# Stick-breaking attention: four units per gather, in pairs of query tiles

### Which function is being tuned?

```python
def block(args):
    i, qi = args
    z = jnp.einsum('bhqd,bhkd->bhqk', qi, kh).astype(jnp.float32) * scale
    q_pos = i * QBLK + jnp.arange(QBLK)
    strict = key_pos[None, :] < q_pos[:, None]
    log_1mb = jnp.where(strict, jax.nn.log_sigmoid(-z), 0.0)
    after = lax.cumsum(log_1mb, axis=3, reverse=True) - log_1mb
    a = jnp.where(strict, jnp.exp(jax.nn.log_sigmoid(z) + after), 0.0)
    return jnp.einsum('bhqk,bhkd->bhqd', a.astype(vh.dtype), vh)
```

### What does the change do?

Units are ordered by pairs of query tiles: for each chunk come the first tile's two sides, then the second tile's two sides. The gather runs in every second step, for four units at once (both tiles, both sides); one matmul moves the weights of both tiles, 256 columns, over one load of values. In the diagonal chunk the second tile has one block of keys more, which is gathered by itself. The copy-out takes both tiles at once. Kept weights get eight slots instead of six, and the gather runs eight units behind the scores instead of six.

```diff
-        for i in range(tiles):
-            for c in range(i // per, -1, -1):
-                keys = (i % per + 1) * P if c == i // per else BANK
-                for side in range(2):
-                    units.append((pair, i, c, side, keys, c == i // per, c == 0))
+        for first in range(0, tiles, 2):
+            for c in range(first // per, -1, -1):
+                for i in (first, first + 1):
+                    keys = (i % per + 1) * P if c == i // per else BANK
+                    for side in range(2):
+                        units.append((pair, i, c, side, keys, c == i // per, c == 0))
...
-    SLOTS, W_SLOTS, T_SLOTS, LEFTS = 4, 8, 6, 4
+    SLOTS, W_SLOTS, T_SLOTS, LEFTS = 4, 8, 8, 4
...
-    T_AT, AV_AT, OUT_AT = 4, 6, 7
+    T_AT, AV_AT, OUT_AT = 4, 8, 9
...
+        def gathered(n):
+            return n // 4 + 1
...
                 def gather_values(n):
                     pair, i, c, _, keys, head_of_tile, end_of_tile = units[n]
-                    wait_copies(pe, n)
+                    wait_copies(pe, n + 2)
+                    at = i // 2 % 2
                     if head_of_tile:
                         if i % per == 0:
                             pe.wait_ge(loads.v_loaded[c], 16 * (pair + 1))
-                        wait_past(pe, o_out, pair * tiles + i - 1)
+                        wait_past(pe, o_out, (pair * tiles + i) // 2 - 1)
                     blocks = keys // P
                     for b in range(blocks):
                         for side in range(2):
                             cut = slice(side * head_dim, (side + 1) * head_dim)
-                            last = nc.tensor.matmul(o_ps[cut, i % 2, 0:P], loads.values(pair, c)[:, b, cut], weight_t[:, (n + side) % T_SLOTS, b],
-                                                    start=head_of_tile and b == 0, stop=end_of_tile and b == blocks - 1)
+                            of = (n + side) % T_SLOTS
+                            last = nc.tensor.matmul(o_ps[cut, at, 0:2 * P], loads.values(pair, c)[:, b, cut],
+                                                    weight_t[:, of:of + 3:2, b].rearrange("p i a q -> p i (a q)"),
+                                                    start=head_of_tile and b == 0, stop=end_of_tile and not head_of_tile and b == blocks - 1)
+                    if head_of_tile:
+                        for side in range(2):
+                            cut = slice(side * head_dim, (side + 1) * head_dim)
+                            last = nc.tensor.matmul(o_ps[cut, at, P:2 * P], loads.values(pair, c)[:, blocks, cut],
+                                                    weight_t[:, (n + 2 + side) % T_SLOTS, blocks], start=False, stop=end_of_tile)
                     last.then_inc(av_done, 1)
...
-                    if n >= AV_AT:
+                    if n >= AV_AT and n % 4 == 0:
                         gather_values(n - AV_AT)
...
                 def copy_turned(n):
                     act.wait_ge(t_done, n // 2 + 1)
                     if n >= T_SLOTS:
-                        act.wait_ge(av_done, past(n - T_SLOTS))
+                        act.wait_ge(av_done, gathered(n - T_SLOTS))
...
-                    act.wait_ge(av_done, past(n))
-                    nc.scalar.copy(yb_t[:, pair, i * P:(i + 1) * P], o_ps[:, i % 2, 0:P]).then_inc(o_out, 1)
+                    act.wait_ge(av_done, gathered(n))
+                    nc.scalar.copy(yb_t[:, pair, i * P:(i + 2) * P], o_ps[:, i // 2 % 2, 0:2 * P]).then_inc(o_out, 1)
...
-                    if w >= 0 and w % 2 == 1 and units[w][6]:
+                    if w >= 0 and w % 4 == 0 and units[w][6]:
                         put_out(w)
...
                     if not head_of_tile:
-                        dve.wait_ge(scanned, n - 1)
+                        dve.wait_ge(scanned, n - 3)
```

More of the change, by code:

```diff
@@ L712, in _ @@
                     if pair:
-                        sp.wait_ge(av_done, past(pair * per_pair - 1))
+                        sp.wait_ge(av_done, gathered(pair * per_pair - 1))
                     if pair == 1:
@@ L730, in _ @@
                     for c in range(chunks - 1, 0, -1):
-                        sp.wait_ge(av_done, past(last_of[(pair, tiles - 1, c)]))
+                        sp.wait_ge(av_done, gathered(last_of[(pair, tiles - 1, c)]))
                         loads.load_v(sp, v, pair + 1, c)
```

### What does the profiler show before the change?

The page is one execution under the profiler, slowest core; times in us unless marked ns, Lnnn a source line. Parts: engine busy times, 40 slices in busy tenths (PEclk is TensorE's granted clock), DMA queues, the critical chain, the costliest instruction groups (busy, mean ns, idle before and its releaser), DMA issues. The chain is left out here.

```text
span 2549.8 us, 46180 instructions
## 1 busy us (share of the span) xinstructions
PE 2434.1 (95%) x15689; PEld 2022.7 (79%) x15691; DVE 1435.7 (56%) x1843; ACT 1186.3 (47%) x2115; POOL 547.7 (21%) x654
## 2 busy tenths in 40 slices
PE   9999999999999999999999999799999999999992
PEld 7888888777777788887888888688877888888881
DVE  5221344598898844444343434758888755565654
ACT  5221211387787611233232321447777645465643
POOL 1000011377777400000000000112222211112112
PEclk9999999999999999999999999899999999999996
DMA  7443322314210143422232322549999766586758
GB/s 264 149 149 116 108 87 112 100 35 171 77 40 17 56 152 103 190 69 91 95 113 90 113 84 85 193 152 386 388 376 367 257 229 204 195 289 204 277 176 306
DMA packets 146481, 424.77 MB, mean 167 GB/s; under 512 B 22602, under 2 KB 31306, under 8 KB 145328
## 3 DMA queue, kind: packets, MB, share of 16 engines
q1 hardware_dynamic: 131952, 387.93, 41.4%
q0 software_dynamic: 14400, 35.05, 5.7%
HBM read 339.65 MB, written 100.66 MB: 173 GB/s over the span
## 5 line engine op out<-in xcount | busy, mean ns | idle before, releaser
L1897 DVE TENSOR_TENSOR moe_w_lo<-moe_w_lo_raw,moe_w_hi (+1 forms) x256 | 298.9, 1221 | 62.7 <-ACT moe_w_hi L1893 56.3
L702 POOL TENSOR_TENSOR stick_weight<-stick_left 128x512 f32<-128x512 f32 (+3 forms) x320 | 288.4, 911 | 85.3 <-DVE stick_left L836 69.5
L1893 ACT CAST moe_w_hi<-moe_w_lo_raw (+1 forms) x256 | 256.1, 1052 | 51.1 <-DMA moe_w_lo_raw<-in_w 27.1
L836 DVE TENSOR_TENSOR_SCAN stick_left<-stick_z_ps,stick_left,stick_any_row 128x512 f32<-128x512 f32 x192 | 236.2, 1271 | 27.1 <-ACT stick_z_ps L797 25.4
L797 ACT ACTIVATE stick_z_ps<-stick_z_ps 128x512 f32<-128x512 f32 (+3 forms) x320 | 168.6, 537 | 61.1 <-PE stick_z_ps L745 44.8
L75 PE MATMUL exp_g_ps<-moe_w_hi,exp_x_hi 128*128 x376 | 151.2, 402 | 10.8 <-DVE exp_x_lo L2427 10.5
L805 ACT COPY stick_weight_t<-stick_t_ps 128x512 f32<-128x512 f32 (+3 forms) x320 | 152.1, 531 | 12.5 <-PE stick_t_ps L763 11.2
L75 PE MATMUL proj_z_ps<-proj_w_hi,proj_h_hi 128*128 128x512 f32 x384 | 151.8, 395 | 2.5 <-DVE proj_h_lo L409 2.5
L2451 DVE TENSOR_TENSOR moe_w_lo<-moe_w_lo_raw,moe_w_hi 128x1024 f32 (+1 forms) x128 | 148.1, 1220 | 8.7 <-ACT moe_w_hi L2407 8.7
L75 PE MATMUL exp_y_ps<-moe_w_hi,exp_h_hi 128*128 128x512 f32 x376 | 150.4, 400 | 2.3 <-DVE exp_h_lo L2447 2.3
L77 PE MATMUL proj_z_ps<-proj_w_hi,proj_h_lo 128*128 128x512 f32 x384 | 150.1, 391 | 0.0
(11 more groups left out here) (317 smaller groups left out, 5643.7 us busy)
## 6 DMA issues: line engine op xcount, KB each, us to landing
moe_w_lo_raw<-in_w SPq DMA_DIRECT2D x384, 512.0 KB, 12.8
proj_w_lo_raw<-in_w_in SPq DMA_DIRECT2D x40, 256.0 KB, 6.3
proj_xs<-in_x SPq DMA_DIRECT2D x16, 512.0 KB, 4.6
qt_scratch<-proj_qk_out SPq DMA_DIRECT2D x16, 512.0 KB, 2.8
kt_scratch<-proj_qk_out SPq DMA_DIRECT2D x16, 512.0 KB, 2.8
mix_q<-qt_scratch SPq DMA_DIRECT2D x16, 512.0 KB, 5.3
mix_out_xs<-in_x SPq DMA_DIRECT2D x16, 512.0 KB, 4.5
x_scratch<-mix_out_xs SPq DMA_DIRECT2D x16, 512.0 KB, 3.0
```

Of the source, the lines that this page charges most:

```text
L702: nc.gpsimd.tensor_tensor(weight[:, n % W_SLOTS, 0:keys], row[:, c * BANK + 1:c * BANK + keys + 1], row[:, c * BANK:c * BANK + keys], ALU. ...
L836: nc.vector.tensor_tensor_scan(row[:, c * BANK:c * BANK + keys][:, ::-1], back, any_row[:, 0:keys], start, ALU.mult, ALU.bypass).then_inc( ...
L1893: nc.scalar.copy(self.w13_hi[:, self.w13_at(e, i)], self.w13_raw[:, self.w13_at(e, i)]).then_inc(self.w13_cut, 1)
L1897: ops.tensor_tensor(self.w13_lo[:, self.w13_at(e, i)], self.w13_raw[:, self.w13_at(e, i)], as_f32(self.w13_hi[:, self.w13_at(e, i)]), ALU. ...
```

### How fast was the old version?

| what | us |
|---|---|
| median of three runs (2551.84 to 2555.11) | 2552.19 |
| the profiled execution's own time | 2551.48 |
| its span | 2549.8 |
| VectorE's first scan in the attention stage starts at | 486.6 |
| the stage's last copy-out of a tile starts at | 863.3 |
| TensorE busy of 80 us, from 600 to 680 | 78.14 |
| VectorE, ScalarE, GpSimd busy in the same 80 us | 72.03, 65.48, 62.81 |

### What was predicted before the run?

TensorE was taken to set the attention stage's pace, about level with VectorE. Stalls of 0.35 us against 0.16 saved gave +11 us over full groups; partly hidden in score-slot waits, the sum was put at +9 us: 2561 us, range 2543 to 2579.

### Did it help?

New time over old: 1.0065, so slower.

The changed kernel takes 2568.84 us (2567.34 to 2569.76), beside 2552.02 us for the kernel before in the same comparison: a ratio of 1.0065, 95% interval 1.0048 to 1.0082. It is slower by 16.8 us.

The account below looks back on a forecast made before the run.

Parts of the forecast that it names:

- Value loads are not what the gather pays for: TensorE's gather is paced by columns; only one tail, about 0.16 us of 1.03, goes per four units, at most 13 us.
- Transposes would wait for copies: Every second set of transposes waits for ScalarE's PSUM copy: TensorE stalls about 0.35 us or more per full group, against 0.16 saved.
- Nearly nothing for the shorter ones: Net loss of +0.2 us falls on some 56 full groups, 11 us; groups of shorter units lose nearly nothing.
- The uneven spacing of scores can starve them: VectorE's scans, themselves unchanged, can be starved by unevenly spaced scores from TensorE; no size given.
- level: Per attention step, TensorE's transposes, gather and scores take 2.54 us, against VectorE's two scans of 1.28, 2.56 us.
- The order of the units: Pairs of short diagonal units might feed VectorE better; with stalls hidden and 13 us of tails, 2540 us; faster by over 0.2%: 0.25.

### Why was the prediction right, and where it was not?

The main cause of the 16.8 us is the gather of four units in one step, the lump. Cut into halves, one in each step, with the same order and the same wide matmuls (only the copy-out comes two units later), the kernel took 2546.18 us instead of 2568.84: the lump costs about 22.7 us. The new order of units with the old gather gains 5.4 us (2546.05 against 2551.42), and the difference, about 17 us, is what was measured.

- **Value loads are not what the gather pays for: right.** The forecast was that halving the loads leaves the streaming of columns, and saves 0.16 us per four units. In the trace after, the 16 records of a full gather last 1.95 us and the last of them 0.379, so they are (1.95 - 0.379) / 15 = 0.105 us apart at 256 columns; before it was (1.09 - 0.273) / 15 = 0.054 us at 128. Twice the columns, nearly twice the time. To the next scores the lump takes 809.05 - 807.17 = 1.88 us, against 2 x 1.03 = 2.06 before: 0.18 us saved per four units. It did not reach the end: TensorE's busy time from 600 to 680 us fell by 5.2 us, in part because fewer units fit there (66 scans instead of 69), while the stage grew by 15.6.
- **Transposes would wait for copies: right in kind.** The forecast was a stall of 0.35 us or more in each full group of four, 11 us in all after the saving. The weight loads of the transposes waited 38.1 us for copies instead of 1.3. With a third PSUM bank for transposes, which takes most of that wait away, the changed kernel took 2560.36 us instead of 2568.84: some 8 us of the time.
- **"Nearly nothing for the shorter ones": wrong.** The forecast put +0.2 us on each of some 56 groups of full units (there are 48) and nearly nothing on the 32 groups of diagonal chunks, which have the shorter units (128 and 256 keys, or 384 and 512). The starts of the 320 scans tell where VectorE lost time. Each unit is given the time from the start of the scan before it to its own start; these are the sums in us, for the new order with four gathers:

| gather | units of diagonal chunks | full units behind them |
|---|---|---|
| of two units in each step | 140.6 | 225.0 |
| of four in one step (the changed kernel) | 150.5 | 235.7 |
| of four in one step, third bank for transposes | 147.7 | 229.8 |
| of four in halves | 141.2 | 223.9 |

  Against the gather of two, the changed kernel lost 10.7 us at the full units, 0.22 us for each of the 48 groups, about what was forecast. But it lost 9.9 us at the diagonal chunks, 0.31 us for each of the 32 groups. The wait for copies lay there too: of its 38.1 us, 14.9 stood before transposes of full groups and 23.2 before those of diagonal ones. A lag can begin before the unit at which it shows, as scores are made up to four units ahead. How a stretch of full units loses can be seen in the last one, first in the changed kernel, then with the new order and the old gather:

```profile
862.06 9.98 DVE L848 TENSOR_TENSOR_SCAN stick_left<-stick_z_ps,stick_left,stick_any_row 128x512 f32<-128x512 f32 x8 [0.20 <-ACT stick_z_ps L809]
872.24 1.28 DVE L848 TENSOR_TENSOR_SCAN stick_left<-stick_z_ps,stick_left,stick_any_row 128x512 f32<-128x512 f32 x1 [0.20 <-ACT stick_z_ps L809]
```

```profile
838.27 14.28 DVE L842 TENSOR_TENSOR_SCAN stick_left<-stick_z_ps,stick_left,stick_any_row 128x512 f32<-128x512 f32 x12
```

  With the lump eight scans take 872.24 - 862.06 = 10.18 us to the start of the next, 1.27 us apiece; with the old gather twelve run at (14.28 - 1.28) / 11 = 1.18 us.
- **"The uneven spacing of scores can starve them" (VectorE's scans): it was left without a size, and what the third bank does not cure is the larger part.** VectorE's wait for sigmoids is 57.6 us after, 38.0 before. With the third bank for transposes in place, cutting the lump in two gave 15.1 us more (2545.23 against 2560.36), and VectorE's wait fell from 51.4 to 38.6 us.
- **TensorE and VectorE "level": a little off.** The forecast counted two scans of 1.28 us, 2.56 us a step. But a scan's record begins before the last one's ends: in the kernel before, five in a row last 6.04 us, so they start (6.04 - 1.28) / 4 = 1.19 us apart, 2.38 us a step.

```profile
834.35 6.04 DVE L836 TENSOR_TENSOR_SCAN stick_left<-stick_z_ps,stick_left,stick_any_row 128x512 f32<-128x512 f32 x5 [0.20 <-ACT stick_z_ps L797]
```

- **The order of the units: not in the sum.** It was only thought of as a chance; with the old gather it gains 5.4 us, which hides part of the lump's cost. VectorE's wait for sigmoids is the same with either order (37.9 and 38.0 us), so the gain is not in that wait; what it is was not isolated. The kernel measured for it also has half as many copy-outs, each of two tiles.

So the direction was right, and so was one of its reasons. That the number, +9 us, came as near as it did is partly luck: a loss of 9.9 us at the diagonal chunks and a gain of 5.4 us by the order were both left out, and they work against each other.

That the lump costs about 22.7 us, and that about 8 of them go away with a third bank for transposes, is shown by runs. That the other 15 us are late scores is read from the waits and the timeline, and not shown. The changed kernel with a fifth score slot and still two banks for transposes did not bring it out: it took 2567.79 us, the wait for score slots fell from 34.7 to 10.1 us, and the wait for copies rose from 38.1 to 61.5. More slots and three banks together were not tried.

### What carries over to other kernels?

Merging two pieces of work of one engine into one larger piece keeps its sum and changes its rhythm: everything else in that engine's program is held up for longer at a time, here 1.9 us instead of 1.0. Ask how long the slots of the others last, in the steady part and where the units are shortest alike (here the loss was 10.7 us at full units and 9.9 us at the diagonal chunks); and look for buffers that were emptied just in the gap that the merge closes. If the merge is wanted, cut it again along another side: here by key blocks, one half in each step, so that a load is still used for both tiles and the rhythm stays (2546.18 us).

### What did the hardware show beyond that?

The loads of the gather's stationary side take 0.132 to 0.137 us each in the records, but the matmuls of the two column halves follow each other every 0.054 us at 128 columns and every 0.105 us at 256. If a load added time of its own to each record, the two distances would not stand almost exactly as the columns do: from 0.054 = load + s and 0.105 = load + 2 s, the load's share is 0.003 us, an estimate that takes the time per column to be the same in both. (The program's 1088 gather matmuls before show as 2176 records, two each; its 2176 transposes show as one each, and not as two.)

The Trainium skill, in "TensorE: Matmul & The Clock Gate", section "The mechanism", states in one of its points that a weight load overlaps with running matmuls only when it is for another group of rows. By that point the two column halves here, which use all rows, would pay for each load; the distances measured here do not agree, and they decide.
